# Moving two RMS norms of a token mixer from the inputs of the output projection to its results

## The edit

`u` is rounded and multiplied unscaled, and `y * silu(z)` is turned unscaled. The products of the gated heads are gathered in banks 0 to 3 and those of the state-space heads in banks 4 to 7. The sums of squares of `u` come from 16 matmuls of `u` by itself behind the second unit, whose diagonal VectorE picks. ScalarE scales banks 0 to 3 into `y` once the fourth unit is done. The gate is broadcast behind the sixth unit, with 1 already added. VectorE multiplies the scaled part by the gate and adds it to `x` ahead of the residual, whose own step then scales by the other norm. `keep_busy` ahead of the first unit goes, and the last group of `within` (matmuls of the state-space heads) moves behind the first unit.

```diff
 # ScalarE
+                def gated_high(b):
                     act.wait_ge(yo_ps, layer + 1)
                     act.wait_ge(gate_done, 4 * layer + b + 1)
-                    act.activation(usq[:, 2 * b:2 * b + 2], u[:, 2 * b:2 * b + 2], ACT.Square).then_inc(gsq_done, 1)
+                    for h in (2 * b, 2 * b + 1):
+                        act.activation(mgh[:, h], u[:, h], ACT.Copy, scale=pcol[:, layer, ONW + h:ONW + h + 1]).then_inc(mgh_done, 1)
...
+                    if i == 2:
+                        act.wait_ge(gram_done, layer + 1)
+                        act.activation(gs[:], gs[:], ACT.Sqrt, bias=epsb[:, 0:1], scale=1.0 / D).then_inc(grms_done, 1)
...
                     if i == 5:
+                        act.wait_ge(rg_done, layer + 1)
+                        act.wait_ge(gemm_done, first_wout[layer] + 4)
+                        for q in range(4):
+                            ins = act.activation(y[:, q // 2, q % 2 * 512:q % 2 * 512 + 512], B[q][:], ACT.Copy, scale=gs[:, q // 2:q // 2 + 1])
+                        ins.then_inc(part_done, 1)
+                    if i == 7:
                         gb_evac(2 * layer)
 # TensorE
-                pe.wait_ge(proj_evac, WIN * layer + 19)
-                square_sums(0)
-                square_sums(1)
-                within(7)
-                square_sums(2)
-                square_sums(3)
-                pe.wait_ge(y_done, 4 * (layer + 1))
-                keep_busy(2, 24)
+                def gram_sums():
+                    pe.wait_ge(y_done, 4 * (layer + 1))
+                    for t in range(NT):
+                        for h in range(GH):
+                            ins = pe.matmul(B[7][:, t * P:t * P + P], u[:, h, t * P:t * P + P], u[:, h, t * P:t * P + P], start=(h == 0), stop=(h == GH - 1), skip_group_check=True)
+                    ins.then_inc(gram_ps, 1)
...
-                    deep(first_wout[layer] + i, 0, sh, sl, KK * (i % 4), NT, i == 0, i == WOUT - 1)
+                    deep(first_wout[layer] + i, 0, sh, sl, KK * (i % 4), NT, i % 4 == 0, i % 4 == 3, 4 * (i // 4), i == WOUT - 1)
+                    if i == 0:
+                        within(7)
                     if i == 1:
-                        pe.wait_ge(yn_done, layer + 1)
+                        gram_sums()
+                        pe.wait_ge(yz_done, layer + 1)
                         for b in range(4):
+                            if b == 3:
+                                pe.wait_ge(gram_done, layer + 1)
...
-                    if i == 3:
-                        pe.wait_ge(msl_done, layer + 1)
+                    if i == 5:
+                        pe.wait_ge(part_done, layer + 1)
                         broadcast_gate(2 * layer)
 # VectorE
+                dve.wait_ge(sv_ps, 4 * (layer + 1))
+                for h in range(GH):
+                    gated_low(h)
+                lo(first_wout[layer] + 1)
                 gather_y(6)
                 gather_y(7)
-                dve.wait_ge(grms_done, layer + 1)
-                link(dve.reciprocal(rroot[:], B[0][:, 0:SEQ]))
-                for b in range(4):
-                    dve.tensor_tensor(u[:, 2 * b:2 * b + 2], ... rroot ..., ALU.mult).then_inc(u_done, 1)
...
                 ins.then_inc(yz_done, 1)
+                dve.wait_ge(gram_ps, layer + 1)
+                for t in range(NT):
+                    ins = dve.tensor_tensor_reduce(gram[:], B[7][:, t * P:t * P + P], ident[:], 1.0, 0.0, ALU.mult, ALU.add, gs[:, t:t + 1])
...
-                for t in range(NT):
-                    ins = dve.tensor_scalar(y[:, t], y[:, t], ss[:, 6 + t:7 + t], None, ALU.mult)
...
+                dve.wait_ge(part_done, layer + 1)
+                dve.wait_ge(gb_done, 2 * layer + 1)
+                for t in range(NT):
+                    link(dve.tensor_tensor(y[:, t], y[:, t], gbc[:], ALU.mult))
+                    step(dve.tensor_tensor(x[:, t], x[:, t], y[:, t], ALU.add))
                 residual(2 * layer, lambda q: B[4 + q][:], scratch, first_wout[layer] + WOUT)
 # in residual
+                    if n in (0, 2):
+                        link(dve.scalar_tensor_tensor(tmp(q), source(q), ss[:, 6 + t:7 + t], gbc[:, half * 512:half * 512 + 512], ALU.mult, ALU.mult))
+                    else:
                         link(dve.scalar_tensor_tensor(tmp(q), gbc[:, half * 512:half * 512 + 512], 1.0, source(q), ALU.add, ALU.mult))
```

More of the change, by code:

```diff
@@ L138, in hybrid_trunk @@
         vsq, _ = place("vsq", [P, NT, D], at=at_z)
-        usq, _ = place("usq", [P, KD, SEQ], at=at_xbc + KD * SEQ * 4)
         gbc, _ = place("gbc", [P, D], at=at_a)
@@ L143, in hybrid_trunk @@
         xdec, _ = place("xdec", [P, D], at=at_xbc + D * 4)
[L144 to L147, removed]
+        mgh, _ = place("mgh", [P, KD, SEQ], F32R, at=at_xbc + KD * SEQ * 4)
+        mgl, _ = place("mgl", [P, KD, SEQ], F32R, at=at_v)
+        msh, _ = place("msh", [P, KD, SEQ], F32R, at=at_hTh)
+        msl, _ = place("msl", [P, KD, SEQ], F32R, at=at_hTl)
         hT, _ = place("hT", [P, KD, SEQ], at=at_xbc)
@@ L151, in hybrid_trunk @@
         yoff, _ = place("yoff", [P, HPG * HD], at=at_bc + 4096)
-        rroot, _ = place("rroot", [P, SEQ], at=at_bc + 5120)
+        gram, _ = place("gram", [P, P], at=at_bc + 5120)
         gtmp, _ = place("gtmp", [P, 2, SEQ], at=at_bc + 6144)
@@ L205, in hybrid_trunk @@
         ss, _ = place("ss", [P, 8])
+        gs, _ = place("gs", [P, 2])
         table_load, _ = place("table_load", [P, 1])
@@ L220, in hybrid_trunk @@
          wsT_done, dtw_landed, hv_landed, dt_ps, dt_abs, dt_exp, dA_done, acs_ps, acs_done, acs_exp, proj_evac,
-         conv_done, silu_done, bs_landed, v_sq, v_sum, v_ms, v_done, sv_ps, gate_done, gsq_done, gss_ps, grms_done, u_done,
+         conv_done, silu_done, bs_landed, v_sq, v_sum, v_ms, v_done, sv_ps, gate_done, gram_ps, gram_done, grms_done, rg_done, part_done,
          mgh_done, mgl_done, xs_ps, xs_done, cb_ps, cb_done, skip_done, xdt_done, xdt1_done, bm_done, st_ps, st_done, decin_done,
-         seg_ps, seg_done, decay_done, wdec_done, yd_ps, yo_ps, y_done, yz_done, yms_done, yn_done, yT_ps,
+         seg_ps, seg_done, decay_done, wdec_done, yd_ps, yo_ps, y_done, yz_done, yms_done, yT_ps,
          msh_done, msl_done, diag_done, gb_ps, gb_done, x_tile, tile_done, x_done, act_order, dve_order, pool_order,
@@ L231, in hybrid_trunk @@
             "wsT_done dtw_landed hv_landed dt_ps dt_abs dt_exp dA_done acs_ps acs_done acs_exp proj_evac "
-            "conv_done silu_done bs_landed v_sq v_sum v_ms v_done sv_ps gate_done gsq_done gss_ps grms_done u_done "
+            "conv_done silu_done bs_landed v_sq v_sum v_ms v_done sv_ps gate_done gram_ps gram_done grms_done rg_done part_done "
             "mgh_done mgl_done xs_ps xs_done cb_ps cb_done skip_done xdt_done xdt1_done bm_done st_ps st_done decin_done "
-            "seg_ps seg_done decay_done wdec_done yd_ps yo_ps y_done yz_done yms_done yn_done yT_ps "
+            "seg_ps seg_done decay_done wdec_done yd_ps yo_ps y_done yz_done yms_done yT_ps "
             "msh_done msl_done diag_done gb_ps gb_done x_tile tile_done x_done act_order dve_order pool_order "
@@ L533, in _ @@
                 norm += 1
-                def square(b):
+                def gated_high(b):
                     act.wait_ge(yo_ps, layer + 1)
                     act.wait_ge(gate_done, 4 * layer + b + 1)
-                    act.activation(usq[:, 2 * b:2 * b + 2], u[:, 2 * b:2 * b + 2], ACT.Square).then_inc(gsq_done, 1)
+                    for h in (2 * b, 2 * b + 1):
+                        act.activation(mgh[:, h], u[:, h], ACT.Copy, scale=pcol[:, layer, ONW + h:ONW + h + 1]).then_inc(mgh_done, 1)
                 for i in range(WIN):
@@ L598, in _ @@
                     if i >= 17:
[L599 to L606, removed]
+                        gated_high(i - 17)
+                gated_high(3)
                 hi(first_wout[layer] + 1)
@@ L617, in _ @@
                             act.wait_ge(yT_ps, 4 * layer + k // 2 + 1)
-                            act.activation(msh[:, k], B[k // 2][:, k % 2 * SEQ:k % 2 * SEQ + SEQ], ACT.Copy,
+                            act.activation(msh[:, k], B[4 + k // 2][:, k % 2 * SEQ:k % 2 * SEQ + SEQ], ACT.Copy,
                                            scale=pcol[:, layer, SSDW + k:SSDW + k + 1]).then_inc(msh_done, 1)
                     if i == 5:
+                        act.wait_ge(rg_done, layer + 1)
[4 more added lines that the diff above has]
+                    if i == 7:
                         gb_evac(2 * layer)
@@ L778, in turned, with deep @@
                 ins.then_inc(gemm_done, 1)
-            def deep(n, turn, xh, xl, k0, nt, start, last):
+            def deep(n, turn, xh, xl, k0, nt, start, last, bank=4, by_tile=None):
                 unit(n, turn)
                 h, l = whl(n, KK)
-                by_tile = last and nt == NT
+                by_tile = last and nt == NT if by_tile is None else by_tile
```

(65 more changed lines are left out.)

## What the kernel has to compute

```python
def rms_norm(x, eps=1e-6):
    return x * lax.rsqrt(jnp.mean(x * x, axis=-1, keepdims=True) + eps)

y_ssd  = rms_norm(y * silu(z)) * norm_w            # state-space heads, width 1024
y_gmlp = rms_norm(u * sv) * out_norm_w             # gated heads, width 1024
mix = concatenate([y_ssd, y_gmlp], axis=-1) @ w_out[i]
x = x + (1.0 + g1) * mix                           # g1: 1024 values of the layer
h = rms_norm(x) * (1.0 + sc2) + sh2                # input of the channel mixer
...
```

## Baseline

| | |
|---|---|
| three runs | median 1517.65 us (1517.39 to 1519.58) |
| profiled execution | 1515.29 us, span 1513.4 us |
| PE busy | 1391.6 us (92%) |
| DVE busy | 1245.7 us (82%) |
| ACT busy | 954.6 us (63%) |
| chain that ended last | PE 61%, DVE 22%, issue 8%, ACT 6% |
| L1159 DVE `wl<-raw,wh`, one | 2307 ns |
| L494 ACT `wh<-raw`, one | 1913 ns |
| L1168 DVE product of the conditioning, one | 1325 ns |

### One profiled run, no edit

The page is one execution under the profiler, slowest core; times in us unless marked ns, Lnnn a source line. Parts: engine busy times, 40 slices in busy tenths (PEclk is TensorE's granted clock), DMA queues, the critical chain, the costliest instruction groups (busy, mean ns, idle before and its releaser), DMA issues.

```text
span 1513.4 us, 21570 instructions
## 1 busy us (share of the span) xinstructions
PE 1391.6 (92%) x7859; PEld 1181.3 (78%) x7865; DVE 1245.7 (82%) x1392; ACT 954.6 (63%) x949; POOL 72.6 (5%) x63
## 2 busy tenths in 40 slices
PE   1998999999998998999899999999999999999994
PEld 0997878799996997867778777887778877788773
DVE  6697588877776787685798999989999899998996
ACT  3475654533433676654466877668777687867883
POOL 0004210000000022201000000000000000000000
PEclk9998999999999999999999999999999999999997
DMA  9657324687883736322498999989999899999991
GB/s 369 242 216 280 109 108 152 251 322 294 310 308 129 279 123 257 113 96 83 165 349 342 373 372 419 342 336 379 372 412 347 336 380 372 408 340 349 378 410 69
DMA packets 69300, 427.30 MB, mean 282 GB/s; under 512 B 9312, under 2 KB 11744, under 8 KB 23008
## 3 DMA queue, kind: packets, MB, share of 16 engines
q1 hardware_dynamic: 69216, 426.12, 72.9%
HBM read 425.05 MB, written 1.05 MB: 282 GB/s over the span
## 4 chain that ended last, share of the span: by engine, by line
PE 61%; DVE 22%; issue 8%; ACT 6%; DMA 2%; POOL 0%; SPq 0%; DVEq 0%; ACTq 0%
PE bank L748 17%; PE bank L749 16%; PE bank L750 16%; DVE wl L1584 9%; DVE wl L1159 3%; ACT wh L679 3%; PE bank L1039 2%; ACT wh L494 2%; PE bank L1064 2%; DVE adaw L1168 2%; PE bank L1065 2%; PE bank L1087 1%; DMA raw<-in_win_units 1%; DVE mixed L1578 1%; DMA raw<-in_ada_first 1%
## 5 line engine op out<-in xcount | busy, mean ns | idle before, releaser
L1584 DVE TENSOR_TENSOR wl<-raw,wh 128x2048 fp32r<-128x2048 f32 x261 | 592.4, 2287 | 51.6 <-ACT wh L679 50.4
L679 ACT ACTIVATE wh<-raw 128x2048 fp32r<-128x2048 f32 x261 | 494.5, 1912 | 65.4 <-PE bank L750 64.8
L1159 DVE TENSOR_TENSOR wl<-raw,wh 128x2048 fp32r<-128x2048 f32 x92 | 212.2, 2307 | 99.0 <-ACT wh L494 98.4
L494 ACT ACTIVATE wh<-raw 128x2048 fp32r<-128x2048 f32 x92 | 175.8, 1913 | 126.3 <-PE bank L750 94.3
L748 PE MATMUL bank<-wh,hTh 128*128 128x256 f32 x608 | 176.2, 290 | 2.0 <-DVE hTl L1187 2.0
L749 PE MATMUL bank<-wl,hTh 128*128 128x256 f32 x608 | 173.4, 285 | 0.0
L750 PE MATMUL bank<-wh,hTl 128*128 128x256 f32 x608 | 173.0, 285 | 0.0
L1064 PE MATMUL bank<-wh,jobs 128*128 128x512 f32 x352 | 144.8, 411 | 9.1 <-DVE wl L1584 7.6
L748 PE MATMUL bank<-wh,jobh 128*128 128x512 f32 x352 | 143.2, 407 | 10.7 <-issue 5.7
L749 PE MATMUL bank<-wl,jobh 128*128 128x512 f32 x352 | 138.8, 394 | 0.0
L750 PE MATMUL bank<-wh,jobl 128*128 128x512 f32 x352 | 138.7, 394 | 0.0
(11 more groups left out here) (301 smaller groups left out, 2526.6 us busy)
## 6 DMA issues: line engine op xcount, KB each, us to landing
raw<-in_moe_units SPq DMA_DIRECT2D x264, 1024.0 KB, 7.0
raw<-in_win_units SPq DMA_DIRECT2D x40, 1024.0 KB, 7.8
adaw<-in_ada_w SPq DMA_DIRECT2D x80, 512.0 KB, 4.4
raw<-in_dense_units SPq DMA_DIRECT2D x33, 1024.0 KB, 9.1
raw<-in_wout_units SPq DMA_DIRECT2D x16, 1024.0 KB, 4.8
raw<-in_ada_first SPq DMA_DIRECT2D x8, 1024.0 KB, 14.2
x<-in_x SPq DMA_DIRECT2D x2, 512.0 KB, 9.5
wsraw<-in_gmlp_ws SPq DMA_DIRECT2D x2, 512.0 KB, 9.0
```

What stands on the lines that cost most here:

```text
L494: act.activation(pair_of(n)[0], raw[:, slot(n)], ACT.Copy).then_inc(hi_done, 1)
L679: act.activation(pair_of(n)[0], raw[:, slot(n)], ACT.Copy).then_inc(hi_done, 1)
L1159: dve.tensor_tensor(l, raw[:, slot(n)], h.bitcast(F32), ALU.subtract).then_inc(split_done, 1)
L1584: dve.tensor_tensor(l, raw[:, slot(n)], h.bitcast(F32), ALU.subtract).then_inc(split_done, 1)
```

## Expected

TensorE was taken to bound the kernel, VectorE's weight splits close behind. Layer 0 losing 2.3 us and layer 1 gaining about 0.5 us made plus 1.8 us: 1519.3 us, range 1512.5 to 1525 us.

## Measured

New time over old: 1.0039, so close to no change.

The kernel after takes 1523.82 us (median of six runs, 1522.74 to 1525.24) against 1517.52 us before (1516.21 to 1519.58): the ratio of the runs is 1.0039, 95% interval 1.0026 to 1.0052, and the medians lie 6.3 us apart. The profiled execution took 1524.58 us with a span of 1522.8 us.

A forecast was written before the change was run, and what follows sets the result against it.

The forecast's parts named there:

- within 0.2%: Whole kernel: time stays within 0.2% of the kernel before, chance 0.52; faster by more 0.20, slower by more 0.28.
- the slow clock: TensorE after its idle wait, without filler: real matmuls run slowly, 8 us at 0.79, worth 1.7 us per layer.
- layer 1: Output projection stage of layer 1, without the conditioning's products: gains about 0.5 us.
- the gain of the earlier start: First unit of the output projection: begins near 210.9 us instead of 219.1 us, 8.2 us earlier in each layer.
- the start of the third unit: Second low split waits for VectorE's diagonal, near 229.8 against 229.93 us; third unit starts 0 to 2 us early.
- The 16 products of u by itself: TensorE, between the units: 16 matmuls of u by itself take 4.4 us, which before lay in the wait.
- the tail of layer 0: VectorE ahead of layer 0's residual: four new passes, 4.7 us, end near 266.9 us; layer 0 loses 2.3 us.
- The faster outcome: Clock stays high and VectorE splits the third unit early: each layer keeps 3 of 8.2 us, 1512 us.

## Looking back

### Why the prediction was partly wrong

The forecast was 1519.3 us, by its sum 1.8 us over the kernel before (on the median of 1517.65 us known then the sum gives 1519.5), with "within 0.2%" as the likeliest outcome (0.52). It came to 1523.8 us, 6.3 us over and 0.4% slower, an outcome that had a chance of 0.28. That is on the forecast side of no change and inside the range of 1512.5 to 1525 us, by 1.2 us, but three and a half times as large a loss. Part of the closeness is luck: the slow clock cost several us more than was charged for it, while with the clock held high both layers end earlier than forecast (layer 0 is 1.4 us late instead of 2.3, layer 1 is 1.8 us early instead of 0.5).

**The main cause is the clock of TensorE behind two waits that the change leaves empty in each layer.** The first is ahead of the first unit of the output projection (6.24 us), the second ahead of the third (2.21 us). With matmuls of zeros put into both waits, and nothing else changed, the kernel took 1517.4 us, 0.9995 times the one before (0.9982 to 1.0008), and the stretch from the last gating matmuls to the residual became 4.1 us shorter in layer 0 and 4.0 us in layer 1. The granted clock between 209 and 215 us of the trace went from 0.50, that is the lower level of 1.2 GHz, to 1.00, or 2.4 GHz. With only the first wait filled it took 1518.4 us, ratio 1.0007 (0.9994 to 1.0019), so the first wait carries most of the loss.

**Right: the gain of the earlier start.** Forecast 8.2 us per layer, measured 8.0 us in both: the first unit of the output projection begins as soon as its first low parts are there.

**Mis-sized: the slow clock.** The prediction charged 1.7 us once per layer, from a stretch of the kernel before with a mean clock of 0.79. Measured: 2.4 us in the first unit, whose twelve first matmuls took 5.13 instead of 2.75 us, and 1.7 us more in the third unit, which the prediction left out. It had TensorE wait a little there, and did not ask what a second wait does to the clock. The two make 4.1 us per layer instead of 1.7. The prediction also held that what the first unit loses is hidden ahead of the third; it is not, as the moved state-space matmuls, and all that hangs on them, wait behind the slow first unit. By the stage alone (from the last gating matmuls to the residual, both layers) the forecast was +1.8 us, the measured change +7.8 us, and with both waits filled -0.3 us. So filling the waits is worth 8.1 us of the stage, of which the prediction had charged 3.4 us at most. The Trainium skill, "TensorE: Matmul & The Clock Gate", section "HAM oscillation — how this bites in real kernels", describes waits between groups of matmuls that let the clock fall, so that each next group starts slowly. By that rule the trace agrees for the waits of 6.24 us here and of 3.50 us (with the moved state-space group put back); of the eight of 2.2 us in four kernels, six were followed by a slow stretch and two were not.

**Right only with the clock held high, and wrong in reason: the start of the third unit.** Forecast at the same time or up to 2 us early. Measured against the last gating matmuls it was 0.7 us late, and with both waits filled 1.8 us early. The prediction held it to be set by VectorE's picking of the diagonal of u's products. In the trace VectorE is done with that and still waits 0.77 us for ScalarE, whose high part comes behind a table load of 1.28 us. The prediction had no row for that load: in the kernel before it is done earlier, for the root of u's norm, and now it stands in the chain. The chain as a whole begins at the last group of state-space matmuls, which the change puts behind the first unit. With that group alone put back ahead of it, the kernel took 1520.4 us, ratio 1.0018, and the third unit started 1.9 us earlier. The two effects are not separate, as the group then no longer waits behind the slow first unit. The 16 products of u by itself cost 3.7 us of TensorE (forecast 4.4), inside that chain and not in addition to it.

**Right in mechanism, short in size: the tail of layer 0.** The prediction saw that VectorE's four passes of 4.8 us come after the last products of the conditioning and hold the residual back by 2.3 us. Measured, the stage of layer 0 was 5.5 us longer. With both waits filled 1.4 us are left, while layer 1 is 1.8 us shorter than before. Of the 4.1 us that filling gives back in layer 0, 2.7 us is the earlier start of VectorE's last low split of the weights, and 1.4 us is a shorter wait for the conditioning's weights (0.46 instead of 1.87 us), which was not traced to the clock. The prediction left such a wait out. It put the end of the passes at 266.9 us, but in the kernel before the last product had ended at 263.9 us, 0.93 us of waiting included, and 4.7 us of passes behind it end at 268.6 us. With the passes put ahead of the last two products, the way from that split to the residual became 2.0 us shorter, so it is VectorE, with its wait for these weights, that holds the end there; a gain in the time of the whole kernel was not resolved (1521.6 us, ratio 1.0040, 1.0026 to 1.0054).

**Wrong for layer 1.** Forecast 0.5 us gained, measured 2.3 us lost; with the waits filled it gains 1.8 us. The step that failed is the clock again. The passes are hidden there: they end at 715.5 us, and the residual waits for TensorE until 716.35 us.

**The faster outcome did not come.** A time of 1512 us, the strongest way to the other side, needed a clock that stays high and a third unit split ahead of need, so that each layer keeps 3 us of the 8.2. Even with filler that keeps it high, the kernel is no faster than before: layer 1 gains 1.8 us, and layer 0 gives 1.4 us back in its tail. Not tried: both waits filled together with the state-space group or the passes moved, a table load moved out of the chain, and the broadcast of the gate ahead of the sixth unit.

### What to carry to other kernels

When a change lets TensorE's next work begin earlier, look at what stood in the gap. Here the filler that was removed with the wait had also taken the slow stretch on itself, and two new waits of 6.2 and 2.2 us let the work behind them start at 0.43 instead of 0.23 us a matmul. That was worth more than everything else in the change. Moving work off the wait ahead of a stage also moves whatever hangs on it: here one microsecond of matmuls put behind a slow first unit delayed the third by 1.9 us. And a pass that is cheap by itself costs its full length where its engine already ends last.

### What was unexpected of the hardware

- With only the first wait filled, the same wait of 2.21 us of TensorE was followed by a slow stretch in layer 0 (pitch 0.43 us from 1.6 us behind its end, until 233.9 us) and by none in layer 1 of the same execution. In the kernel after, where the wait had the same length, the slow pitch was there from the first matmul in both layers; with the passes ahead of the last two products, a wait of 2.23 us had no slow stretch behind it in layer 0, and one of 2.21 us had one in layer 1. A wait of 1.3 us had none behind it in either layer.
- VectorE's product of 128x1024 takes 1.22 us alone and 3.41 us while GpSimd multiplies two tiles of the same size, and two such products of GpSimd took 6.85 us there: moving 2.4 us of VectorE's work to GpSimd made the stage 0.7 us longer in both layers together, and the kernel 0.27% slower than leaving it (ratios 1.0066 and 1.0039, whose intervals overlap a little).
- A root on ScalarE that had been free cost 1.28 us of table load once the earlier root that shared its table was gone. The Trainium skill, "ScalarE: Activation LUTs", section "What ACT_TABLE_LOAD costs", gives about 1283 ns for the load, which the row of 1.28 us agrees with.
